# Two of the four short-convolution tiles made by GpSimd instead of VectorE

## What was changed

GpSimd waits until the convolution's inputs are there and makes tiles 2 and 3 after it has issued index blocks up to 17 and the key blocks 0 and 1, ahead of index block 18. VectorE's `conv(2)` and `conv(3)` are left out. GpSimd's tiles use no `scalar_tensor_tensor`: a tap is a `tensor_scalar` into a scratch tile (`rstd`) and a `tensor_tensor` that adds it, so a tile takes 15 instructions. Two marks (semaphore values) tell GpSimd that the inputs are written.

```diff
+        pool_p, pool_s = rstd[:, 0:NPR], rstd[:, NPR:T].rearrange("p (b t) -> p b t", t=NS)
...
-        def index_and_keys(eng, ln, who, mine, L, lo):
+        def index_and_keys(eng, ln, who, mine, L, lo, between=None):
             for upto, keys in ((18, (0, 2)), (22, (2, 4)), (24, (4, 6)), (32, (6, 6))):
                 index_blocks(eng, ln, who, mine, L, lo, upto)
                 kv_blocks(eng, ln, who, mine, L, *keys)
+                if between and upto == 18:
+                    between()
                 lo = upto
...
-                index_and_keys(eng, po, "pool", (2, 3), L, 0)
+                def conv(i):
+                    g, step = nc.gpsimd, lambda: po.up("pool_step")
+                    zp = zx[:, i, 0:2 + NPR]
+                    zs = zx[:, i, 2 + NPR:ZX].rearrange("p (b s) -> p b s", b=NB)
+                    c_s = cgate[:, i, NPR:T].rearrange("p (b t) -> p b t", t=NS)
+                    o_s = ob[:, i, NPR:T].rearrange("p (b t) -> p b t", t=NS)
+                    g.tensor_tensor(zp[:, 2:], zp[:, 2:], cgate[:, i, 0:NPR], ALU.mult).then_inc(*step())
+                    g.tensor_tensor(zs[:, :, 2:], zs[:, :, 2:], c_s, ALU.mult).then_inc(*step())
+                    eng.wait_ge(*po.own())
+                    g.tensor_copy(cvo[:, i, NB, :], zp[:, NPR:NPR + 2]).then_inc(*step())
+                    g.tensor_copy(cvo[:, i, 0:NB, :], zs[:, :, NS:NS + 2]).then_inc(*step())
+                    for j in range(3):
+                        wj = par(L, "cw", 4 * j + i)
+                        to_p, to_s = (ob[:, i, 0:NPR], o_s) if j == 0 else (pool_p, pool_s)
+                        g.tensor_scalar(to_p, zp[:, j:j + NPR], wj, None, ALU.mult).then_inc(*step())
+                        g.tensor_scalar(to_s, zs[:, :, j:j + NS], wj, None, ALU.mult).then_inc(*step())
+                        eng.wait_ge(*po.own())
+                        if j:
+                            g.tensor_tensor(ob[:, i, 0:NPR], ob[:, i, 0:NPR], pool_p, ALU.add).then_inc(*step())
+                            g.tensor_tensor(o_s, o_s, pool_s, ALU.add).then_inc(*step())
+                            eng.wait_ge(*po.own())
+                    g.tensor_tensor(ob[:, i, :], ob[:, i, :], bgate[:, i, :], ALU.mult).then_inc(*step())
+                    eng.wait_ge(*po.own())
+
+                def last_convolutions():
+                    eng.wait_ge(*po.after("conv_states"))
+                    eng.wait_ge(*po.after("conv_in_pool"))
+                    conv(2)
+                    conv(3)
+                    po.mark("conv_done")
+
+                index_and_keys(eng, po, "pool", (2, 3), L, 0, last_convolutions)
...
                         if c4 % 2 == 0:
                             eng.wait_ge(*ve.after("prompt_exp", 4))
-                        if c4 == 2 and i == 0:
-                            conv(2)
...
                 prompt_softmax(1)
-                conv(3)
-                ve.mark("conv_done")
                 index_in(2)
```

More of the change, by code:

```diff
@@ L1441, in body @@
                 ac.mark("conv_in")
+                ac.mark("conv_in_pool")
                 rwkv_inputs(0, 2)
@@ L1911, in body @@
                     eng.wait_ge(*ve.own())
+                ve.mark("conv_states")
                 eng.wait_ge(*ve.after("conv_in"))
```

## The computation

```python
def shortconv_mixer(u, conv0, w_conv):
    bg, cg, xin = jnp.split(u, [B_DIM, 2 * B_DIM], axis=-1)
    z = cg * xin
    zp = jnp.concatenate([conv0.astype(z.dtype), z], axis=1)
    y = zp[:, 0:T] * w_conv[0]
    for j in range(1, CONV_W):
        y = y + zp[:, j:j + T] * w_conv[j]
    return bg * y, zp[:, -(CONV_W - 1):]
```

## Baseline

| what | value |
|---|---|
| time, median of 3 runs | 2246.31 us (2243.41 to 2248.09) |
| the profiled execution: its own time, its span | 2246.43 us, 2244.8 us |
| busy share of the span: PE, DVE, ACT, POOL | 95%, 61%, 36%, 11% |
| chain that ended last, by engine | PE 76%, DVE 14%, SP's issues 4%, ACT 3% |
| layer 0: VectorE's tile 3, begin to end | 411.12 to 414.18 us |
| layer 0: GpSimd issues its last index page | 403.63 us |
| layer 0: TensorE reads the last index pages | 419.26 us |
| layer 0: last index scores copied, selection begins | 425.44 us |

### Its profile

How to read it: one execution, slowest core, us unless ns; L and a number is a source line. 1 busy time by engine, 2 the same in 40 slices (tenths; PEclk the granted TensorE clock), 3 DMA queues, 4 the chain that set the end, 5 groups by cost and what they waited for, 6 DMA issues and landing times.

```text
span 2244.8 us, 37909 instructions
## 1 busy us (share of the span) xinstructions
PE 2129.0 (95%) x14968; PEld 1849.8 (82%) x14968; DVE 1366.6 (61%) x2194; ACT 802.5 (36%) x1155; POOL 241.4 (11%) x412
## 2 busy tenths in 40 slices
PE   7999989789999999999999999888899999999998
PEld 7999986334688799999999999853357878999998
DVE  6665568784442656665666655878754425576645
ACT  4334534233220334333543344341332204353333
POOL 1000003444100000000010000144340000000000
PEclk9999999999997999999999999989999969999999
DMA  6445534466401344545445455335562013444452
GB/s 260 171 167 188 178 116 134 118 181 209 150 20 41 113 169 147 172 159 180 152 163 191 169 185 166 129 111 151 176 207 112 20 41 131 159 170 164 168 186 78
DMA packets 118307, 331.29 MB, mean 148 GB/s; under 512 B 18225, under 2 KB 75698, under 8 KB 88050
## 3 DMA queue, kind: packets, MB, share of 16 engines
q1 hardware_dynamic: 97314, 282.11, 36.7%
q0 software_dynamic: 17248, 41.69, 6.2%
q10 hardware_dynamic: 3568, 5.07, 0.6%
HBM read 323.73 MB, written 5.07 MB: 146 GB/s over the span
## 4 chain that ended last, share of the span: by engine, by line
PE 76%; DVE 14%; SPq 4%; ACT 3%; issue 2%; DMA 1%; ACTq 0%; DVEq 0%
PE bank L536 75%; SPq L434 3%; DVE ring_r L1779 2%; ACT arena_r L1319 2%; PE bank L539 1%; SPq L398 1%; DVE tmp L1898 1%; DVE arena L2206 1%; DVE arena L1987 1%; DVE arena L1977 1%; DVE m L1985 1%; DVE rstd L1810 1%; DVE stat L2011 0%; DVE arena L2009 0%; DVE arena L2024 0%
## 5 line engine op out<-in xcount | busy, mean ns | idle before, releaser
L536 PE MATMUL bank<-arena_r 128*128 128x288 f32 x3920 | 972.5, 297 | 2.9 <-DVE h_r L1784 1.3
L536 PE MATMUL bank<-arena_r,ring_r 128*128 128x288 f32 x2928 | 865.2, 295 | 0.0
L536 PEld LDWEIGHTS bank<-arena_r 128*128 128x128 f32 x3920 | 684.5, 189 | 8.6 <-DVE h_r L1784 5.1
L1779 DVE TENSOR_TENSOR ring_r<-ring,arena_r 128x2048 fp32r<-128x2048 f32 x214 | 485.0, 2287 | 231.9 <-ACT arena_r L1319 231.2
L536 PEld LDWEIGHTS bank<-arena_r,ring_r 128*128 128x128 f32 x2928 | 551.5, 188 | 0.0
L1319 ACT ACTIVATE arena_r<-ring 128x2048 fp32r<-128x2048 f32 x214 | 406.8, 1908 | 281.2 <-PE bank L536 268.3
L536 PE MATMUL bank<-h_r,arena_r 128*128 128x288 f32 (+1 forms) x1296 | 385.6, 298 | 0.0
L536 PE MATMUL bank<-arena 128*128 128x128 f32 (+12 forms) x2288 | 274.5, 313 | 41.9 <-DVE arena L2003 14.4
L536 PEld LDWEIGHTS bank<-arena 128*128 128x128 f32 (+7 forms) x2288 | 205.8, 181 | 99.8 <-issue 42.1
L536 PE MATMUL bank<-tmp_r,arena_r 128*128 128x288 f32 x896 | 265.0, 296 | 0.0
L536 PEld LDWEIGHTS bank<-h_r,arena_r 128*128 128x128 f32 (+1 forms) x1296 | 245.5, 189 | 1.0
(11 more groups left out here) (311 smaller groups left out, 2080.5 us busy)
## 6 DMA issues: line engine op xcount, KB each, us to landing
ring<-in_w SPq DMA_DIRECT2D x230, 1024.0 KB, 4.9
ring<-in_v SPq DMA_DIRECT2D x128, 128.0 KB, 3.0
ring<-in_v POOLq DMA_DIRECT2D x128, 128.0 KB, 3.2
ring<-in_k POOLq DMA_DIRECT2D x80, 128.0 KB, 3.5
ring<-in_k SPq DMA_DIRECT2D x80, 128.0 KB, 3.6
arena<-in_k SPq DMA_DIRECT2D x48, 128.0 KB, 3.7
arena<-in_k POOLq DMA_DIRECT2D x48, 128.0 KB, 3.6
arena<-in_ki POOLq DMA_DIRECT2D x80, 32.0 KB, 2.1
```

The source lines that it names most:

```text
L536: state["last"] = nc.tensor.matmul(out, lhsT, rhs, start=start, stop=stop, skip_group_check=True)
L1779: tt(as_r(w_), w_, as_r(slab_r[:, m_ % ROUNDED, :]).bitcast(F32), ALU.subtract).then_inc(*ve.up("dve_step"))
```

## A guess before measuring

The prediction took VectorE to set the pace where the change acts. Removing 2 tiles x 3.06 us x 2 layers = 12.2 us, less about 1 us for slowed VectorE instructions and index scores 6, gave 2235 us, range 2231 to 2243 us.

## On the chip

New time over old: 0.9952, so close to no change.

The kernel after took 2233.24 us (median of 5 runs, 2231.0 to 2236.09), the kernel before, measured beside it, 2246.31 us (5 runs). The ratio is 0.9952 with a 95% interval of 0.9939 to 0.9964: faster by about 0.5%. The profiled execution took 2236.09 us, its span is 2234.4 us.

What follows compares the result with a forecast made beforehand.

Steps and rivals of the forecast that it cites:

- the main term: VectorE in both layers: tiles 2 and 3, 3.06 us each, leave the chain to the last index scores; 12.2 us removed.
- The step that missed: GpSimd behind key block 1: a tile takes 6 to 7 us, both 12 to 15; about 1 us of gain lost.
- those from block 24 on: GpSimd's index pages: issued at about the same time as before, ending at 403.6 us; TensorE reads them at about 413.
- The forecast slower case: GpSimd tiles of 20 us or more, last pages 25 us late: about 2254 us; chance of slower by over 0.2% 0.05.

## Afterwards

### Why the prediction was right

The forecast was 2235 us, faster; the kernel took 2233.24 us. The direction and the main term held. Two smaller terms were off in opposite directions, and that they nearly cancel is luck.

**Main cause, forecast and shown.** VectorE made convolution tiles 2 and 3 in the index stage while TensorE, and through it everything up to the last index scores, waited for VectorE. A tile took 3.06 us, twice per layer in two layers: 12.2 us. With the change the stage from VectorE's long sum over `h` to the start of the selection fell from 130.6 to 118.1 us in both layers together, 12.5 us. With VectorE making the same two tiles itself, but in its wait for TensorE's last index scores, the kernel took 2227.4 us against 2243.41 us of the kernel before measured beside it, and the stage 114.5 us. So what counted was to take the tiles off the chain; that GpSimd took them over was not needed for it.

**The step that missed: the size of GpSimd's work and what it disturbs.** The prediction put a tile on GpSimd at 6 to 7 us, from one instruction of 0.62 us, both at 12 to 15 us, inside the 15.5 us for which GpSimd had waited anyway, and took off about 1 us in all. The trace of after shows 20.3 us for both. The mis-sized parts are the `tensor_scalar` of 128x256, 0.92 us at least where 0.62 had been assumed, the additions, 0.72 us, and the small instructions, 0.19 to 0.60 us and one of 2.44 us instead of 0.2 to 0.35. The price came in two forms:

- VectorE is slower beside GpSimd. Seven `scalar_tensor_tensor` of 128x128 took 3.86 us after and 2.68 us before. With GpSimd's work added to an otherwise unchanged kernel the time rose by a ratio of 1.0016, and the stretch up to the first copied index scores grew by 1.5 us in each layer; after the change it grew by 1.42 and 1.35 us. That is 2.8 us. The Trainium skill, page "GPSIMD Engine Reference", section 1 (Specifications), says that GpSimd shares its memory interfaces with VectorE and that they contend when a VectorE instruction has two inputs in SBUF, or runs in a mode with two ports. With that rule the trace agrees in part: at 354.85 us, as GpSimd began, a sum of two SBUF tiles took 0.78 instead of 0.46 us, and the product behind it, of a PSUM bank and a table, took the same 0.46 us as ever. But a product and a sum of two SBUF inputs at 356.04 and 356.52 us, beside GpSimd's small instructions, took their usual 0.45 and 0.46 us.
- The index pages behind the tiles are issued late: the last at 408.50 instead of 403.63 us in layer 0, where the prediction had those from block 24 on at about their old time. TensorE waited for them 2.1 us in layer 0 and 4.0 us in layer 1. In layer 0 this cost nothing that can be seen (stretch to the selection 29.3 us, against 29.65 us with the tiles left out), since VectorE's second softmax was still running; in layer 1 VectorE then waited 2.16 us for TensorE, and it cost about 1.3 us (31.2 against 29.9 us).

Together, with the tiles left out altogether, the stage took 114.3 instead of 118.1 us and the kernel 2229.25 us. So GpSimd's part costs 3.8 us, where the prediction had 1.

**The term that was missing.** Without the tiles the stage is 16.3 us shorter, 4.1 us more than their own 12.2 us. The prediction counted VectorE's time alone and put nothing for what TensorE loses behind its waits. The traces show the 4.1 us at two places:

- Behind tile 2, 2.4 us. TensorE stood idle for 3.26 us until VectorE had made tile 2 and the next probabilities, and VectorE then waited for TensorE's scores of the second softmax: 2.01 to 2.07 us in both layers of the three kernels with tile 2 at this place (before, with GpSimd's work added, with only tile 3 moved), 0.87 or 0.88 us in both layers of the three without it (after, with the tiles left out, with the tiles made later by VectorE). In layer 0 TensorE's granted clock there was 0.57 before and 0.50 with only tile 3 moved (at or near 1.2 GHz), and 1.00 (2.4 GHz) in the kernel after and with the tiles made later.
- Behind the second softmax, 1.6 us. From VectorE's first copy there to the selection it took 11.2 and 12.2 us before and 10.9 us in both layers with the tiles left out. The 16 transposes took 3.65 and 3.68 us before, 3.14 and 3.56 us with the tiles left out, where TensorE still waits 3.7 to 3.8 us ahead of them.

With only tile 3 moved, the stretch that held the tiles gained 6.5 us against the tile's own 6.1; with both tiles left out it gained another 4.3 us in layer 0 and 5.5 us in layer 1, against 3.06 us for tile 2. So the extra came with tile 2. The Trainium skill, page "TensorE: Matmul & The Clock Gate", Part 1, says that an idle TensorE is put to 1.2 GHz, which agrees with these rows. That the clock makes up the whole 4.1 us is argued from the rows; no run held the clock fixed.

The kernel after had no full clock throughout either: behind the wait of 2.10 us for an index page it was 0.66 from 403 to 408 us, but 1.00 at the 16 transposes, which took 1.97 us. They follow the late index scores without a wait, and so the late pages gave a part of their price back in layer 0.

The sum in the prediction's form is then 12.2 + 4.1 - 3.8 = 12.5 us, where it had 12.2 - 1 = 11.2 us. The forecast slower case, tiles of 20 us and more and pages some 25 us late, did not come: the tiles took 10.9 and 9.3 us, and the last page in layer 0 was 4.9 us late in the trace, 6.3 us counted from the long sum over `h`. Its price was not worked out either: 25 us against 16 us of slack makes 9 us per layer and some 2264 us, where it named 2254 us.

### What to carry to other kernels

When an engine on the chain does work that nobody waits for yet, look first for a wait of the same engine later in the stage: here VectorE's own wait of 6.5 us held both tiles (6.2 us), and the stage took 114.5 us where handing them to GpSimd took 118.1 us. The whole kernels, 2227.4 and 2233.24 us, were measured each beside the kernel before, with ratios of 0.9932 and 0.9952 whose intervals overlap. Work given to an engine that also issues transfers has to fit in the waits between its issues, and must be priced by each kind of instruction, not by the one kind that the trace happens to have. Work on which TensorE waits can be worth more than its length: tile 2 took 3.06 us on VectorE, and with both tiles left out the stretch that held them was 4.3 and 5.5 us shorter than with tile 2 alone still there.

### What the runs showed of the hardware

On GpSimd, in the kernel after, a `tensor_scalar` of 128x256 with a column of parameters was slower (0.92 us at least) than most of the `tensor_tensor` with two inputs of that size (additions 0.72 to 0.79 us), and the products of 128x256 with a broadcast input that the kernel makes elsewhere were faster than both, at 0.62 us. On VectorE they took 0.34 and 0.42 us, and a whole tile 3.06 us against 10.9 and 9.3 us on GpSimd.

GpSimd is slower beside VectorE too. A `tensor_scalar` of 128x32 on GpSimd, 0.36 to 0.60 us otherwise, took 2.44 us; it began at 359.42 us and ended at 361.86, just behind this one sum of two SBUF tiles on VectorE in the timeline of after (359.07 to 361.63 us), whose length (2.56 us) was the same in the kernel before:

```profile
359.07 2.56 DVE L1996 TENSOR_TENSOR h<-h_r,arena_r 128x2304 f32<-128x2304 f32 x1 [1.88 <-PE bank L571]
```

The same happened with GpSimd's work added (2.33 us) and with tile 3 alone (2.60 us).
